# A trunk of two layers on eight cores: layer 1 scores its memory through transposed key weights, gates run first, all convolution taps run on VectorE, and landed weights get more places

### What is the reference?

```python
memn = rmsnorm(mem, norm_mem)
for l in range(2):
    h = rmsnorm(x, norm_mix[l])
    if l == 0:
        q, fz, iv, g, ga, gg = split(h @ even_w_in)          # six times 512 columns
        o_a = hgrn2_mixer(q, fz, iv, g, lb, out_norm)         # 4 heads of 128, decays from fz
        o_b = silu(layernorm(causal_conv(ga * sigmoid(gg), conv_w)))   # 31 taps, 512 channels
        mix = concat(o_a, o_b) @ even_w_out
    else:
        mix = sliding_window_attention(h, w_qkv, sinks) @ w_o  # 16 query heads, 4 key heads
    x = x + mix
    q = (rmsnorm(x, norm_xattn[l]) @ w_q)                     # 4 heads of 256
    k, v = split(memn @ w_kv)
    x = x + (softmax(q @ k.T / 16) @ v) @ w_o
    gt, up = split(rmsnorm(x, norm_ffn[l]) @ w_in)            # hidden 2816
    x = x + (silu(gt) * up) @ w_out
out = rmsnorm(x, norm_final)
```

### What does the change do?

- **Layer 1 keys.** K10 and K11 leave layer 0. Four units K1_00 to K1_11 hold the key weights transposed, one product each, in layer 1 behind XQ11 (`through_keys`): the folded queries (64 columns a head) are multiplied with them as float32, 16 matmuls a unit; ScalarE copies the result out as `queries_t`, and `memory_scores` multiplies it with the normed memory `m_full`, 16 matmuls a half.
- **Order.** The gate's work goes first: the read of the memory and its scaling and transposes move from beside gg and q to behind iv and around g; GpSimd's key products move to VectorE; the copy of b_t moves to ScalarE; V01 moves from before EO0 into layer 0's cross-attention, taken by ScalarE.
- **Taps.** All four channel tiles on VectorE, each instruction waiting for the one four before, in 8 pieces between other work; GpSimd keeps the levels and the roots.
- **Products by units.** XQ00 and XQ01, FI0_0 and FI0_1 are computed first unit, first unit, second unit, second unit, and the second norm half (`norm_turn`) stands behind the first of these pieces. A table of pieces (`plan_pieces`) gives the stream's order and when each unit is free.
- **Norm halves.** `norm_hi` and `norm_lo` read the transposed bank directly, four instructions of 128 columns each with the gain as a column; `norm_gain` goes.
- **Places.** RAW = 6 instead of 4, and others once something has ended: two where xt lay (after g), two in the outputs' room (after the mixer's output and the convolution; until FI0_8), one of the memory (after `m_full`), two of the attended output (in layer 0), and the 8 pair places in layer 1: 17 in layer 1. SP issues at most 12 units ahead of landing. The small inputs of layer 1 (1.6 MiB) move from before FI0_0 to before QKVq0.
- The room that the program reserves for descriptors of DMAs issued in software falls to 1024; the kernel issues none of those.

The core of the diff:

```diff
+RAW = 6
...
+    c("K00 K01", "aaaa", fm=True)
+    c("V00 V01", "aa")
+    c("V10 V11", "vv")
+    c("EO0 EO1 XO00 XO01 QKVq0 QKVq1 QKVk SO0 SO1 XQ10 XQ11 XO10 XO11", "v")
+    c("K1_00 K1_01 K1_10 K1_11", "a", (4,))
...
+    run("V00", 0)
+    run("V00", 1, (0,))
+    run("V00", 1, (1,))
+    for n in range(2):
+        run(f"EO{n}", 0, (0,))
+        run(f"EO{n}", 0, (1,))
+    for u in range(2):
+        for n in range(2):
+            run(f"XQ0{n}", 0, (u,))
+    for i in range(2):
+        for u in range(2):
+            run("V01", i, (u,))
...
+    free = [(-2 * RAW, slot, None, len(UNITS)) for slot in range(RAW)]
+    free += [(FIRST_DIRECT - RING + slot % RING, RAW + slot, ("used", FIRST_DIRECT - RING + slot % RING), len(UNITS))
+             for slot in range(2 * RING)]
+    free += [(CHUNKS["iv"].units[0], slot, ("xt", None), len(UNITS)) for slot in XT_SLOTS]
+    free += [(CHUNKS["K00"].units[1] + 0.2, slot, ("outputs", None), LAST_LATE_ROWS) for slot in ROWS_SLOTS]
+    free += [(CHUNKS["FI0_1"].units[-1], MEMORY_SLOT, ("memory", None), len(UNITS))]
+    free += [(CHUNKS["XO00"].units[0], slot, ("attended", None), FIRST_DIRECT) for slot in ATTENDED_SLOTS]
...
+        if u < FIRST_DIRECT:
+            free.append((u - RING + 0.5, slot, ("split", u), until))
         else:
-            slot, free = DIRECT_SLOTS[d % SLOTS], ("used", u - SLOTS)
-        count[slot] += 1
-        homes.append((slot, 16 * count[slot], free))
+            free.append((u, slot, ("used", u), until))
...
+        mem_k0 = nc.alloc_sbuf_tensor_at("mem_k0", [P, KT, N_MEM], F32, offset=kv_at)
+        queries_t = nc.alloc_sbuf_tensor_at("queries_t", [P, 2, KT, P], F32, offset=kv_at)
+        mem_v = [nc.alloc_sbuf_tensor_at(f"mem_v{layer}", [P, MT, D], F32, offset=kv_at + slot_bytes) for layer in range(2)]
...
+                elif kind == "xt":
+                    sp.wait_ge(product_done, CHUNKS["g"].products[0] + 1)
+                elif kind == "outputs":
+                    sp.wait_ge(s("o_ps"), 1)
+                    sp.wait_ge(s("conv_done"), CT)
+                elif kind == "memory":
+                    sp.wait_ge(s("m_whole"), 1)
+                elif kind == "attended":
+                    sp.wait_ge(s("xo_ps"), 2)
...
+                if u >= LANDINGS:
+                    wait_landed(sp, u - LANDINGS)
...
-            unit(CHUNKS["gg"].units[0])
-            sp.wait_ge(s("x_squared"), 2)
-            sp.dma_start(mem_tok, a["mem"]).then_inc(s("mem_landed"), 16)
+            units("gg", "g")
             for dst, name in ((upto, "upto"), (after, "after")):
                 sp.dma_start(dst[:, :], a[name]).then_inc(s("consts_landed"), 16)
             sp.dma_start(lev_mask[:, :, :], a["lev_mask"]).then_inc(s("consts_landed"), 16)
-            units(CHUNKS["gg"].units[1], "V00")
+            sp.wait_ge(s("xt_lo_ready"), KT)
+            sp.dma_start(mem_tok[:, :, :, :], a["mem"]).then_inc(s("mem_landed"), 16)
+            units("g", "V00")
             sp.wait_ge(s("decay_ps"), 3)
             for n, name in enumerate(("out_norm", "ln_g", "ln_b")):
                 row(late_rows[:, n], a[name], "late_rows_landed")
-            units("V00", "K10")
-
+            units("V00", "EO0")
             sp.wait_ge(s("qt_ps"), 1)
-            sp.wait_ge(s("conv_pool_done"), 1)
             sp.dma_start(x[:, :], a["x_tok"][:, OWN]).then_inc(s("x_landed"), 16)
-            units("K10", "FI0_0")
-
-            sp.wait_ge(product_done, CHUNKS["EO1"].products[0] + 1)
+            units("EO0", "QKVq0")
...
+            def through_keys(half, part):
+
+
+                ch, at, bank, tiles = begin(f"K1_{half}{part}", 0, None)
+                u = tiles[0][0]
+                wait_landed(pe, u)
+                w = home(u)
+                for c in range(4):
+                    for b in range(2):
+                        for d in range(2):
+                            t = (2 * half + d) * P + b * CHUNK
+                            mm = nc.tensor.matmul(bank[:, c * P + b * CHUNK:c * P + b * CHUNK + CHUNK],
+                                                  w[:, 2 * b + d, c * P:c * P + P], y_qt[:, t:t + CHUNK],
+                                                  start=d == 0, stop=d == 1)
+                count_release(mm, at, u, True)
...
             level(-1)
+            mem_turn(0)
+            mem_turn(1)
             gemm("g", 0, x_group(OWN))
+            mem_turn(2)
+            mem_turn(3)
...
+            conv_turn()
             gemm("V00", 0, mem_group(0))
-            gemm("V00", 1, mem_group(1))
...
+                for u in range(2):
+                    for n in range(2):
+                        gemm(f"XQ0{n}", 0, own, halves("a_ready", 0) if n == 0 else None, units=(u,))
+                        if u == n == 0:
+                            norm_turn(1, 1)
                 for half in range(2):
...
-                gemm("K11", 1, memory)
+                gemm("V01", 0, mem_group(0), units=(0,))
...
+                def memory_scores(half):
+                    wait_taken(pe, f"K1_{half}1")
+                    for k in range(KT):
+                        for b in range(2):
+                            mm = nc.tensor.matmul(aux_ps[2 + half][CHUNK * b:CHUNK * b + CHUNK, 0:256],
+                                                  queries_t[:, half, k, CHUNK * b:CHUNK * b + CHUNK],
+                                                  m_full[:, k], start=k == 0, stop=k == KT - 1)
+                    mm.then_inc(s("xs_ps"), 1)
+
+                for half in range(2):
+                    pe.wait_ge(s("xq_turned"), 2 + half + 1)
+                    through_keys(half, 0)
+                    if half:
+                        memory_scores(0)
+                    through_keys(half, 1)
+                direct("V11", 0, mem_rows(0), units=(0,), fold=False)
+                memory_scores(1)
                 direct("V11", 1, mem_rows(1), units=(0,), fold=False)
...
-            gemm("K10", 0, memory)
-            norm_turn(1, 1)
-            for i in range(1, 4):
-                gemm("K10", i, memory)
...
-                act.wait_ge(s("gained"), 2 * (n - 1) + half + 1)
-                copy(a_hi[:, 4 * half:4 * half + 4], by_tile(gained[:, half], P)).then_inc(s("a_hi_ready"), 1)
+                act.wait_ge(s("x_turned"), 2 * (n - 1) + half + 1)
+                for c in range(4):
+                    ins = copy(a_hi[:, 4 * half + c], aux_ps[half][:, c * P:(c + 1) * P],
+                               scale=column(NORM_GAIN[n] + 4 * half + c))
+                ins.then_inc(s("a_hi_ready"), 1)
...
+                settle()
                 for k in range(first, end):
-                    for c in range(2):
+                    for c in range(CT):
                         u, w = u_t[:, c, k:k + P], column(V_CONVW + CT * k + c)
                         if k == 0:
                             ins = ts(conv_y[:, c], u, w, column(V_CONVB + c), ALU.mult, ALU.add)
                         else:
-                            settle(0 if k == B_KW - 1 and c else 1)
+                            if k > first:
+                                settle(CT - 1 - (c if k == B_KW - 1 else 0))
                             ins = stt(conv_y[:, c], u, w, conv_y[:, c], ALU.mult, ALU.add)
                         if k == B_KW - 1:
                             ins.then_inc(s("conv_done"), 1)
                         else:
                             step(ins)
 
-            conv_taps(0, 8)
+            conv_taps(0, 6)
+            dve.wait_ge(s("mem_squared"), MT)
+            ts(mem_ms, mem_ss, 1.0 / D, EPS, ALU.mult, ALU.add).then_inc(s("mem_ms"), 1)
             lo_through("g")
-            conv_taps(8, 16)
-            dve.wait_ge(s("bt_ps"), 1)
-            nc.vector.tensor_copy(b_t, by_head(aux_ps[2][:, :])).then_inc(s("bt_ready"), 1)
-            conv_taps(16, B_KW)
+            def past_key(g):
+                dve.wait_ge(s("decay_exp"), g + 1)
+                dve.wait_ge(s("key_ready"), 1)
+                tt(key[:, g], key[:, g], scratch[:, g], ALU.mult).then_inc(s("past_keys"), 1)
+
+            conv_taps(6, 9)
+            past_key(0)
+            conv_taps(9, 13)
+            past_key(1)
+            past_key(2)
+            conv_taps(13, 20)
             dve.wait_ge(s("qe_exp"), 1)
+            dve.wait_ge(s("qt_ready"), 1)
             tt(qe_t, qe_t, q_t, ALU.mult).then_inc(s("qe_ready"), 1)
+            mem_lo(0)
+            mem_lo(1)
...
-                k = slice(4 * half, 4 * half + 4)
-                tt(a_lo[:, k], by_tile(gained[:, half], P), a_hi[:, k].bitcast(F32),
-                   ALU.subtract).then_inc(s("a_ready"), 1)
+                for c in range(4):
+                    k = 4 * half + c
+                    ins = stt(a_lo[:, k], aux_ps[half][:, c * P:(c + 1) * P], column(NORM_GAIN[n] + k),
+                              a_hi[:, k].bitcast(F32), ALU.mult, ALU.subtract)
+                ins.then_inc(s("a_ready"), 1)
...
```

(23 more changed lines are left out.)

700 lines of the change are left out of this document (388 added, 312 removed).

### What does the profiler show before the change?

One profiled execution on the slowest core, in us unless ns is written; L12 is line 12 of the kernel. 1 busy time (PEld: TensorE's weight loads), 2 busy tenths in 40 slices (PEclk: granted clock), 3 DMA queues, 4 the chain that ended last, 5 costly groups with the idle time before them and its releaser, 6 DMA issues.

```text
span 559.8 us, 7623 instructions; the slowest of 8 cores (548.9 to 559.8 us)
## 1 busy us (share of the span) xinstructions
PE 473.8 (85%) x2667; PEld 357.1 (64%) x2667; DVE 293.8 (52%) x332; ACT 238.3 (43%) x311; POOL 84.0 (15%) x92
## 2 busy tenths in 40 slices
PE   0988689497957999999898999889979999997673
PEld 0777567377956889898676876666435556554342
DVE  1555869999554866754789887772131021110001
ACT  3669994045143464657567576651041011210000
POOL 0000106868994000000000000001000000000000
PEclk9999889888998999999899999999989999998988
DMA  7899442434404867997899999999999999999990
GB/s 185 292 316 325 144 140 98 150 57 151 152 0 151 217 214 213 273 244 240 263 269 330 310 319 323 298 299 304 334 340 336 344 337 337 333 340 338 342 321 28
DMA packets 21828, 140.04 MB, mean 250 GB/s; under 512 B 2464, under 2 KB 3360, under 8 KB 6048
## 3 DMA queue, kind: packets, MB, share of 16 engines
q1 hardware_dynamic: 21792, 139.57, 78.6%
HBM read 139.30 MB, written 0.26 MB: 249 GB/s over the span
## 4 chain that ended last, share of the span: by engine, by line
PE 35%; DMA 28%; DVE 9%; ACT 9%; issue 9%; POOL 7%; SPq 3%; DVEq 0%; ACTq 0%; POOLq 0%
DMA w_raw<-in_stream 14%; DMA w_direct<-in_stream 12%; PE gemm_ps L471 7%; PE gemm_ps L474 6%; DVE w_lo L310 6%; ACT w_hi L304 4%; PE gemm_ps L441 4%; PE gemm_ps L443 4%; PE gemm_ps L442 4%; POOL arena L1710 3%; POOL tap_products L1708 3%; SPq L355 3%; DMA xt_raw<-in_x_feat 2%; PE aux_ps L410 2%; PE gemm_ps L436 2%
## 5 line engine op out<-in xcount | busy, mean ns | idle before, releaser
L310 DVE TENSOR_TENSOR w_lo<-w_raw,w_hi 128x2048 fp32r<-128x2048 f32 (+1 forms) x72 | 159.9, 2240 | 34.3 <-ACT w_hi L304 33.3
L304 ACT ACTIVATE w_hi<-w_raw 128x2048 fp32r<-128x2048 f32 (+1 forms) x72 | 130.9, 1841 | 39.9 <-DMA w_raw<-in_stream 34.2
L471 PE MATMUL gemm_ps<-w_direct,a_full 128*64 128x256 f32 x608 | 72.1, 388 | 3.9 <-DMA w_direct<-in_stream 3.9
L1691 POOL TENSOR_TENSOR stat<-stat,minus_half 128x1 f32<-128x1 f32 (+2 forms) x11 | 9.2, 833 | 431.7 <-DVE stat L1484 195.8
L441 PE MATMUL gemm_ps<-w_hi,xt_hi 128*128 128x512 f32 x112 | 47.2, 421 | 18.0 <-DVE w_lo L310 18.0
L471 PEld LDWEIGHTS gemm_ps<-w_direct,a_full 128*64 128x64 f32 x608 | 43.4, 139 | 26.6 <-issue 7.7
L441 PE MATMUL gemm_ps<-w_hi,a_hi 128*128 128x512 f32 x136 | 55.6, 409 | 0.0
L443 PE MATMUL gemm_ps<-w_hi,a_lo 128*128 128x512 f32 x136 | 54.1, 398 | 0.0
L442 PE MATMUL gemm_ps<-w_lo,a_hi 128*128 128x512 f32 x136 | 54.0, 397 | 0.0
L442 PE MATMUL gemm_ps<-w_lo,xt_hi 128*128 128x512 f32 x112 | 45.4, 405 | 0.0
L443 PE MATMUL gemm_ps<-w_hi,xt_lo 128*128 128x512 f32 x112 | 45.0, 401 | 0.0
(11 more groups left out here) (208 smaller groups left out, 706.0 us busy)
## 6 DMA issues: line engine op xcount, KB each, us to landing
w_raw<-in_stream SPq DMA_DIRECT2D x66, 1024.0 KB, 7.9
w_direct<-in_stream SPq DMA_DIRECT2D x54, 1024.0 KB, 22.6
w_raw<-in_stream SPq DMA_DIRECT2D x6, 512.0 KB, 10.1
xt_raw<-in_x_feat SPq DMA_DIRECT2D x4, 512.0 KB, 10.3
arena<-in_x_tok SPq DMA_DIRECT2D x2, 1024.0 KB, 15.2
arena<-in_mem SPq DMA_DIRECT2D x1, 1024.0 KB, 17.7
w_direct<-in_stream SPq DMA_DIRECT2D x2, 512.0 KB, 31.2
arena<-in_fold_rows SPq DMA_DIRECT2D x2, 384.0 KB, 14.5
```

The costliest lines, as they stand in the source:

```text
L304: nc.scalar.activation(w_hi[:, slot, 0:kt], w_raw[:, slot, 0:kt], ACT.Copy).then_inc(w_hi_ready, 1)
L310: nc.vector.tensor_tensor(w_lo[:, slot, 0:kt], w_raw[:, slot, 0:kt], w_hi[:, slot, 0:kt].bitcast(F32), ALU.subtract).then_inc(w_lo_ready, 1)
L471: mm = nc.tensor.matmul(bank[CHUNK * b:CHUNK * b + CHUNK, 0:256], src(k), w_direct[:, slot, n, folded(b)], start=first, stop=last)
```

### How fast was the old version?

| | |
|---|---|
| median of 3 runs (lowest to highest) | 564.19 us (559.98 to 571.34) |
| the profiled execution's own time | 561.32 us |
| its span, slowest core (all cores) | 559.8 us (548.9 to 559.8) |
| TensorE (PE) busy | 473.8 us, 85% of the span |
| VectorE (DVE) busy | 293.8 us, 52% |
| ScalarE (ACT) busy | 238.3 us, 43% |
| GpSimd (POOL) busy | 84.0 us, 15% |
| moved by DMA | 140.04 MB, mean 250 GB/s |

### Faster or slower?

Run time went down by 9.9%.

The changed kernel takes 0.901 of the time before, with a 95% interval of 0.891 to 0.911: faster. Its profiled execution took 505.02 us, forecast 507.5; a second one took 506.62 us, against 559.98 to 564.19 of the kernel before.

A forecast was written before the change was run, and what follows sets the result against it. Weight traffic was taken to set the end, the early stage to decide when the stream fills. Stages of 156, 71.4, 97 and 172.6 us plus tail gave 504.7, the stream 505; span 506, median 510, range 496 to 536.

The forecast's parts named there:

- Part 1: Front up to V00: taps off GpSimd, level products no longer waiting for them; 178.8 to 156 us.
- Part 2: V00 to layer 0's FFN: eight K10 and K11 products and a residual wait go; 93.9 to 71.4 us.
- 3.0 us for bared waits: V00 to FFN: added for splits and norm halves that K10 had covered; bounds 0 and 8 us.
- this is all path: V00 to FFN: with TensorE busy 90.1 of 93.9 us, dropping K10 and K11 shortens the path by all 23.0 us.
- Part 3: Layer 0's FFN: TensorE sets the pace instead of DMA, thanks to weights landed ahead; 110.3 to 97 us.
- Part 4: Layer 1: TensorE's work, with new key and score products, 172.6 us; stream's last landing at 494, end at 505.
- Two chains nearly equal: Layer 1: TensorE, ending at 504.7 us, and the weight stream, at 505, finish together; 1 us added.
- rival B: Layer 1: the stream is the bound, keeping only 311 GB/s; median 523 us, chance 10%.
- A: Front: VectorE stays the bound, a tap costing 0.41 us, V00 at 173; 527 us, chance 17%.
- C: Front: no gain, V00 stays at 178.8, FFN DMA-paced; median 545 us, 551 with part 2's upper bound, chance 4%.
- D: Front: slower, each tap paying a whole round trip of 1.07 us; 607 us, chance 3%.
- E: Better than forecast: taps at 0.20 us and none of the added waits; 498 us or less, chance 6%.

The follow-up runs named there:

- run 1: Kernel before with all four convolution chains' taps on VectorE, none on GpSimd, and the convolution's turn moved to just ahead of V00: 0.982 of the time before.
- run 2: Changed kernel with convolution chains 2 and 3 back on GpSimd: 0.928 of the time before.
- run 4: Changed kernel with 192 extra matmuls in layer 0, standing for the K10 and K11 products taken out there: 0.942 of the time before.
- run 8: Changed kernel with XQ00, XQ01, FI0_0 and FI0_1 run whole and second norm halves straight behind their residuals: 506.08 us, one time.
- run 3: Kernel before with 168 of the 192 matmuls of K10 and K11 left out: 1.007 of the time before.
- run 5: Changed kernel with 96 of 128 through-product matmuls and 28 of 32 of the score products left out: 0.911 of the time before.
- run 6: Changed kernel with the landing places of the kernel before, 4 in layer 0 and 12 in layer 1: 0.957 of the time before.
- run 7: Changed kernel with 12 landing places instead of 17 in layer 1 only: 0.926 of the time before.

### Why was the prediction right, and where it wasn't?

- **Part 1, V00 at 156.** Measured 150.7, the direction and mechanism right, 5.3 us earlier than forecast. The tap came out as taken: 0.27 us alone. The Trainium skill's rule in "VectorE: DVE Perf Modes", section on the TRN2 errata, would have made it 0.194; the measurement decides, for 0.27. Where the part missed is VectorE's sum. It took 93.5 us for VectorE's work from 60 us on to V00, and it was 85.8; the 2.5 us for collisions (it idled 4.9) came on top of a sum 7.7 us too long. The sum let only taps and w_lo get shorter with GpSimd out of the way; the 14 level products did too, 5.3 us instead of 9.7. One w_lo (2.3 us) of the twelve was made before 60 us, and the convolution's norm (1.9) stood behind V00. Against that all 124 taps, GpSimd's subtractions among them, took 38.4 us and not 34.1. And the part gave the whole gain to GpSimd's half of the convolution: runs 1 and 2 show 18.3 or 9.3 of the 28.7 us by which the output came earlier, as one takes the order.
- **Part 2, V00 to FFN 71.4.** Measured 70.6. The term of 23.0 us for K1's products is confirmed in the changed kernel by run 4 (22.9). The 3.0 us for bared waits met 3.0 us of them by luck: they were put there for splits and norm halves, which took 0.6, while 2.0 are for the recurrence's mixed rows and 0.4 for ScalarE. The wait of 2.5 us for the residual is gone, but run 8 puts no more than 0.9 us on the edit that was to remove it. And "this is all path", read from TensorE being busy 90.1 of 93.9 us, is false for the kernel it was read from: run 3. A busy engine says that it has no room, not that its chain lacks waits behind the work. The 23 us came out because something else covers the chains in the changed kernel; what that is was not shown, and the forecast had priced it as a side matter of 3 us.
- **Part 3, FFN 97.** Measured 99.6. A product steps by 5.70 us from 253 us on, as put; the waits for h came to 2.0, as put. Missing are 0.9 us for the last residual, which had no term, and 1.7 us whose cause stays open. That the stream leads through is right: 322 GB/s, share 1.00, no split waits.
- **Part 4, layer 1.** Forecast 172.6 to the last matmul, measured 174.7, of which 5.4 are waits for transfers. The four through-products took 14.6 us in the chain (15.0 by the row, 13.7 by the Trainium skill, "TensorE: Matmul & The Clock Gate", section on LDWEIGHTS, with the row nearer), the scores 7.2 as forecast. Last landing forecast at 494, measured at 492.7, and 10.6 us from there to the end, so the stream's sum was right to 1.3 us. TensorE's sum, 504.7 against 503.3 us, is as near by luck: 6.1 us too long ahead of the FFN, 4.7 too short behind. "Two chains nearly equal" holds for TensorE's own work being that long; run 5 shows that the stream is the one that sets the end: taking 17 us off the other moves it by 3 at most.
- **The term that was missing.** The forecast gave the places in layer 1 no price; 17 places stood only as an argument against rival B. Runs 6 and 7 show 12 to 15 us. So this is the step of the account of the gain that failed, though the forecast came out: with layer 1's 12 places the same sum would have said the same 510, and run 7 took 517 to 520. What kept 336 GB/s, a rate read from a kernel in which fewer units lay landed, was the places.
- **The rivals.** A (a tap of 0.41) had its condition in GpSimd's traffic, which is gone. B (311 GB/s throughout) would have come true in part with 12 places: 292 GB/s from 320 to 430 us in run 7. C and D didn't happen. E's end of 498 was missed by 7 us. Its added waits, and the 551 of C, are not to be had exactly from the terms given: C's sum with part 2's upper bound is 550, and the last 4 us of E name no source.

In one picture: the stream's queue ends its longest wait for a split, 11.5 us, at 214.9 us, the transfers are full some ten microseconds later, and from there on the end is the bytes left over some 336 GB/s, if places never run out. What stands before that point counts fully (taps back 14 us, keys back 22), what stands behind it is nearly free (through-products 3 at most), and a place too few takes its time where TensorE pauses.

### What carries over to other kernels?

Filler that covers a chain is not priced by its length: taken out alone it gained nothing here, and with the rest of the change it was worth all of it. Work moved from ahead of the point at which the stream fills to behind it is nearly free, as long as landed weights have room while TensorE pauses; so count places for the longest pause, not for the mean pace. A part's worth depends on the parts already there, and so does the place where one reads it: the same edit measured alone and measured last gave 18.3 and 9.3 us at the output, and 12.2 and 14.4 at the end. Test it both ways before giving it a number.

### What did the runs show of the hardware?

- A tap on VectorE, 128 columns with two inputs from SBUF, steps by 0.27 us. While GpSimd subtracts a level, single taps stand for up to 1.16 us; next to GpSimd's convolution a tap stepped by 0.536 us and a level product took 734 ns, 431 without it (run 1). Waiting for the instruction two or four back costs nothing, for the one right ahead 0.10 us.
- With gaps in TensorE's work the granted clock of the stage fell: 0.91 at 75.2 us busy of 90 in run 3, against 1.00 at 88.3 of 90 on the same core before. So part of what was taken out came back as slower matmuls.
- Transfers hold 334 to 336 GB/s over 159 us with 17 places, and drop to 82 GB/s for a slice of 12.9 us with 12, in run 7.
